# Unread products in TensorE's waits between a recurrent mixer's projection and the first expert

**Profile.** One profiled execution on the slowest core, in us unless ns is written; L12 is line 12 of the kernel. 1 busy time (PEld: TensorE's weight loads), 2 busy tenths in 40 slices (PEclk: granted clock), 3 DMA queues, 4 the chain that ended last, 5 costly groups with the idle time before them and its releaser, 6 DMA issues.

```text
span 1716.0 us, 21522 instructions
## 1 busy us (share of the span) xinstructions
PE 1615.6 (94%) x7661; PEld 1326.7 (77%) x7661; DVE 1391.7 (81%) x1115; ACT 1212.4 (71%) x1112; POOL 223.1 (13%) x154
## 2 busy tenths in 40 slices
PE   4999999997997389999999999999999999999995
PEld 1788888785886368888888888888888888888884
DVE  2777888789424879888898898988888989888896
ACT  3688888885213258778877777787777777877774
POOL 0400000003001300211202102102022021020010
PEclk9999999998998589999999999999999999999998
DMA  9323533434659169999999999999999999999995
GB/s 348 96 86 124 166 123 117 137 122 133 224 182 364 56 247 381 371 392 390 370 405 382 361 410 374 378 404 364 399 386 363 407 381 371 401 375 401 373 361 212
DMA packets 107654, 512.05 MB, mean 298 GB/s; under 512 B 11434, under 2 KB 37704, under 8 KB 56400
## 3 DMA queue, kind: packets, MB, share of 16 engines
q1 hardware_dynamic: 99968, 483.39, 72.3%
q0 software_dynamic: 7632, 27.92, 5.8%
HBM read 479.76 MB, written 31.52 MB: 298 GB/s over the span
## 4 chain that ended last, share of the span: by engine, by line
PE 87%; DVE 8%; SPq 2%; ACT 2%; issue 1%; DMA 0%; POOL 0%; ACTq 0%; DVEq 0%; POOLq 0%
PE psum L1500 14%; PE psum L1508 14%; PE psum L1502 14%; PE psum L1554 6%; PE psum L1561 6%; PE psum L1556 6%; PE psum L1268 5%; PE psum L1269 5%; PE psum L1270 5%; PE psum L1541 2%; PE psum L1376 2%; PE psum L1377 2%; PE psum L1378 2%; SPq L301 1%; DVE act_l L906 1%
## 5 line engine op out<-in xcount | busy, mean ns | idle before, releaser
L1155 DVE TENSOR_TENSOR part_l<-raw,part_h 128x2048 fp32r<-128x2048 f32 x380 | 847.6, 2286 | 58.0 <-ACT part_h L579 57.1
L579 ACT ACTIVATE part_h<-raw 128x2048 fp32r<-128x2048 f32 x384 | 720.7, 1917 | 165.7 <-PE psum L1508 94.8
L1500 PE MATMUL psum<-part_h,xgT_h 128*128 128x512 f32 x1024 | 287.3, 398 | 2.4 <-DVE xgT_l L1216 2.1
L1508 PE MATMUL psum<-part_l,xgT_h 128*128 128x512 f32 x1024 | 281.6, 392 | 0.1
L1502 PE MATMUL psum<-part_h,xgT_l 128*128 128x512 f32 x1024 | 281.7, 392 | 0.0
L1502 PEld LDWEIGHTS psum<-part_h,xgT_l 128*128 128x128 f32 x1024 | 194.1, 190 | 41.3
L1508 PEld LDWEIGHTS psum<-part_l,xgT_h 128*128 128x128 f32 x1024 | 193.3, 189 | 41.7 <-DVE part_l L1155 0.8
L1500 PEld LDWEIGHTS psum<-part_h,xgT_h 128*128 128x128 f32 x1024 | 191.1, 191 | 39.9 <-DVE xgT_l L1216 2.5
L1554 PE MATMUL psum<-part_h,hidT_h 128*128 128x512 f32 x512 | 157.9, 390 | 1.4 <-DVE hidT_l L1167 1.4
L1556 PE MATMUL psum<-part_h,hidT_l 128*128 128x512 f32 x512 | 157.7, 389 | 0.0
L1561 PE MATMUL psum<-part_l,hidT_h 128*128 128x512 f32 x512 | 136.9, 389 | 0.0
(11 more groups left out here) (254 smaller groups left out, 2210.6 us busy)
## 6 DMA issues: line engine op xcount, KB each, us to landing
raw<-in_exp_w_gate_dram SPq DMA_DIRECT2D x128, 1024.0 KB, 7.1
raw<-in_exp_w_up_dram SPq DMA_DIRECT2D x128, 1024.0 KB, 6.8
raw<-in_exp_w_down_dram SPq DMA_DIRECT2D x128, 1024.0 KB, 9.4
ada_piece<-in_ada_w_dram SPq DMA_DIRECT2D x16, 1024.0 KB, 6.3
ada_buf<-in_ada_w_dram SPq DMA_DIRECT2D x8, 1024.0 KB, 12.9
u_raw<-in_a_w_in_dram SPq DMA_DIRECT2D x10, 512.0 KB, 3.8
g_raw<-in_a_w_in_dram SPq DMA_DIRECT2D x10, 512.0 KB, 8.5
y_scr<-y_h POOLq DMA_DIRECT2D x10, 512.0 KB, 3.8
```

The costliest lines, as they stand in the source:

```text
L579: return nc.scalar.activation(dst, src, ACT.Identity)
L1155: v.tensor_tensor(part_l[slot][:], raw[slot][:], part_h[high][:].bitcast(F32), ALU.subtract).then_inc(sem["part_l_ready"], 1)
L1500: mm(dst, xgT_h[slot][:, i, :], wh[:, f, :], start=(i == 0), stop=False)
L1508: last = mm(dst, xgT_h[slot][:, i, :], wl[:, f, :], start=False, stop=(i == CHUNKS - 1))
```

**Starting point.**

| | before |
|---|---|
| time, median of 3 runs | 1716.64 us (1716.53 to 1716.76) |
| the profiled execution's own time | 1717.74 us |
| its span | 1716.0 us |
| PE busy | 1615.6 us (94%) |
| DVE busy | 1391.7 us (81%) |
| ACT busy | 1212.4 us (71%) |
| mean granted TensorE clock | 0.97 |

**Reference program.**

```python
def expert_choice_ffn(h, w_router, w_gate, w_up, w_down):
    bsz, n, dm = h.shape
    cap = CAPACITY_FACTOR * n // N_EXPERTS
    aff = jax.nn.softmax((h @ w_router).astype(jnp.float32), axis=-1)
    gate, idx = lax.top_k(jnp.swapaxes(aff, 1, 2), cap)
    xg = jax.vmap(lambda hb, ib: hb[ib])(h, idx)
    hid = jax.nn.silu(jnp.einsum('becd,edf->becf', xg, w_gate)) * jnp.einsum('becd,edf->becf', xg, w_up)
    y = jnp.einsum('becf,efd->becd', hid, w_down) * gate[..., None].astype(h.dtype)
    return jax.vmap(lambda yb, ib: jnp.zeros((n, dm), yb.dtype).at[ib.reshape(-1)].add(yb.reshape(-1, dm)))(y, idx)
...
x = x + mod[:, 2] * y_lat            # y_lat: the mixer, projected
h = modulate(rms_norm(x, norm_ffn_g[l]), mod[:, 3], mod[:, 4])
x = x + mod[:, 5] * expert_choice_ffn(h, router_w[l], exp_w_gate[l], exp_w_up[l], exp_w_down[l])
```

**Change tried.** Before, between and after the pieces of TensorE's work from the last tile to expert 0, it issues fp32 products of the 128x128 identity with 128 columns of `gate5_row`, written to PSUM bank 0 (bank 3 for the last six). Nobody reads them; bank 0 and bank 3 are written anew with `start=True` by real work later. The first six are issued behind a wait for `gate5_row` and for the residual of tile 6.

```diff
+            def keep_warm(count, b=0):
+                for _ in range(count):
+                    mm(bank(b)[:, 0:P], ident[:], gate5_row[:, 0:P], start=True, stop=True)
+
+            pe.wait_ge(sem["gate5_ready"], 2)
+            pe.wait_ge(sem["gated_done"], 2 * (NT - 1))
+            keep_warm(6)
             turn_tile(NT - 1, 1)
+            keep_warm(4)
             route(NT - 1)
+            keep_warm(6)
...
             last.then_inc(sem["sel_turned"], 1)
+            keep_warm(80)
             pe.wait_ge(sem["top_step"], TOP_STEPS)
             nc.tensor.transpose(bank(4)[:, 0:QUAD], least_wide[:], ident[0:QUAD, 0:QUAD]).then_inc(sem["sel_turned"], 1)
+            keep_warm(3)
...
+            keep_warm(6)
             for e in range(MARKED):
                 find_ids(e)
+                keep_warm(2)
...
             turn_rows(0)
+            keep_warm(6, 3)
             for i in range(CHUNKS):
                 gate_product(0, i, 0, first=True)
```

**Predicted.** Bound by a chain of short dependent VectorE, ScalarE and TensorE steps, with TensorE at half clock there; 5.8 us saved (1.75, 0.95, 1.6, some 1.5) less 0.4 us added gives 5.4 us less: 1711.2 us, range 1708.8 to 1716.5.

**Effect.** Run time stayed within half a per cent, down by 0.27%.

The changed kernel takes 1712.85 us (median of 12 runs, 1711.06 to 1714.26), the kernel before 1716.87 us (12 runs on the same chips, 1716.13 to 1718.53). The ratio is 0.9973, 95% interval 0.9966 to 0.9981: 4.0 us less. A second comparison gave 1713.38 against 1717.60 us, ratio 0.9976 (0.9967 to 0.9985). The profiled execution took 1711.4 us itself, with a span of 1709.7 us, so it is one of the quicker ones, and a ledger of its trace alone gives more than the typical gain.

The account below looks back on a forecast made before the run.

Parts of the forecast that it names:

- a saving of 5.4 us: Whole kernel: 5.8 us saved on the path if the clock stays up, less 0.4 us added by two fillers.
- The last tile's router products: Last tile's router products on TensorE: 3.61 us where the tile before took 1.85, saving 1.75 us.
- The length of a filler: Each unread fp32 product takes 0.23 us at full clock; eighty take 18.5 us inside a 22.49 us wait.
- the feared overrun: Long wait: clock not held, eighty fillers need 37 us against 22.49, kernel near 1732 us; slower by over 0.2%: 0.10.
- If the clock stays up: Last tile to first expert's products: condition that fillers keep TensorE's clock at its upper level, saving 5.8 us.
- the products that count places behind the search: Counting products at 575 us: with the last tile's transposes and those behind the softmax, some 1.5 us saved together.
- the forecast's 0.95 us: First expert's row transposes: 1.82 us against 0.87 us for the same ones later, saving 0.95 us.
- The two fillers ahead of the row transposes: Two fillers behind the last token search, in front of the row transposes, cost 0.4 us.
- forecast to fit: Filler groups other than the eighty and the two ahead of the row transposes fit inside their waits.
- forecast 1.6 us: Expert 0's first products: 3.2 us at half clock, 1.6 us less at the upper level.
- The same dip of the clock inside expert 0 is not touched: Inside expert 0: the clock's dip there stays as before, with no gain booked.

**Why the prediction was right in its time and wrong in two steps.**

The forecast was 1711.2 us with a range of 1708.8 to 1716.5, from a saving of 5.4 us, all of it ahead of expert 0's steady products. Measured were 1712.85 us, 4.0 us less than before: the right way, inside the range, and 1.6 us longer than forecast.

The main cause of the gain is the clock that the first sixteen fillers (unread products, 6, 4 and 6 around the last tile's work) hold while that tile passes. The router products of that tile fell from 3.59 to 1.96 us at a granted clock of 1.00 in place of about 0.5. With these sixteen alone the kernel took 1714.27 us, 3.3 us less than before; with all the others alone it took 1716.25 us, 1.4 us less, which the interval doesn't separate from nothing. In the trace with the sixteen alone the transposes behind the softmax and expert 0's first product both came 2.3 us earlier than on the mean of three traces of before. The remaining 1 us of the 3.3 us lies inside expert 0 (0.8 us lost in its first six chunks, 1.9 us gained behind them), and its cause is open, as told below.

- The last tile's router products: forecast a gain of 1.75 us, measured 1.63. Right. With the small transposes around them the search for each expert's best tokens began 2.2 us earlier on the mean of three traces each, and the transpose that ends it 2.2 us earlier.
- The length of a filler: forecast 0.23 us, measured 18.03 / 80 = 0.225 us. Eighty stayed inside the wait of 22.5 us for that search, so the feared overrun, with a kernel near 1732 us, didn't come.
- "If the clock stays up" was the step that failed. The forecast booked the products that count places behind the search and the first expert's row transposes as quick. But eighty fillers end 4.1 to 5.0 us before the wait does, and with that empty time the clock fell: 0.66 to 0.70 in 570 to 580 us, and the counting took 1.81 us as before. With 100 fillers the clock was 1.00 there and the counting took 1.01 us, in the one trace taken, which points to the empty stretch as the cause. The Trainium skill's page "TensorE: Matmul & The Clock Gate", section "Why this matters for your kernels", says to leave no long idle gaps between TensorE's bursts, since one of them brings the lower level back. By that rule the empty 5 us had to cost the clock, and the trace agrees.
- In the seven token searches behind the counting, where two fillers fill somewhat more than half of each wait, the clock held in one trace of three (1.00 in 580 to 590 us) and not in the others (0.83 and 0.66), and the row transposes took 1.04, 1.85 and 1.91 us. So the forecast's 0.95 us came in one trace of three, and even there it was sized too high: the transposes got 0.9 us shorter, but from their start to the first product it was 3.58 us in place of 4.07, 0.5 us less, because VectorE's and ScalarE's copying and splitting of the rows stand between them. The same page says in Part 1, "What's actually happening", that the clock gate's look at activity is "free-running" and does not start anew with a kernel. Traces of one program that differ as these do agree with it; no run here set that phase.
- The two fillers ahead of the row transposes: forecast as a cost of 0.4 us. The transposes began 0.26 us behind the start of the last token search without them, 0.74 us with them at the upper level and 1.22 to 1.26 us at the lower: a cost of 0.5 to 1.0 us. So these fillers cost twice as much in just the runs in which they failed to hold the clock.
- Together: from the end of the search to the first product the forecast had a gain of about 1.5 us, and the traces show a loss of 0.9 us on the mean (2.2 us ahead becomes 1.3): 0.8 us lost ahead of the row transposes, 0.2 us ahead of the searches, where the three fillers before the counting outlast the wait that they stand in (forecast to fit), and 0.2 us gained behind the transposes. The kernel with the first sixteen alone reached its first product at 46.92 us from the last tile's transposes, the changed one at 47.26 to 48.27. The fillers behind the softmax thus make expert 0 start later. They pay this back in its first six weight chunks, 16.5 us against 17.9 to 18.1: forecast 1.6 us, measured 1.5.
- "The same dip of the clock inside expert 0 is not touched" was the second step that failed. The traces have the stretch from the eighth search to the second expert's row transposes at 30.6 to 30.7 us before and 27.7 to 28.9 us in the changed kernel, 2.6 us less on the mean. It goes with the clock in that stretch (0.78 against 0.82 to 0.88), and the kernels with either half of the fillers have 28.8 and 29.2 us. Why the lower level comes less often there isn't settled. More fillers in its waits raised the clock to 0.95 and left the stretch at 28.35 us, with a wait of 1.00 us for VectorE's splitting on the way.

So the forecast was near partly by luck: a loss of 0.9 us where it had a gain of 1.5, and a gain of 2.6 us further on that it hadn't booked at all. Up to the eighth token search, inside expert 0, where its whole 5.4 us had to be in, the traces show 2.8 us. The three traces of before come from executions of 1717.7 to 1718.4 us, above the medians of 1716.9 and 1717.6, so their ledger of 5.7 us in all (mean spans of 1716.5 and 1710.8 us) is larger than the 4.0 us of the medians. I take the stages from the traces and the size of the gain from the timed runs.

**What to carry to other kernels.**

Fill first the short waits between real products, where a fallen clock makes critical work slow: sixteen products there gave 3.3 us, and about a hundred in the long waits behind gave 1.4 us alone, which the runs don't separate from nothing. See how early a filler block ends. Blocks that ended 3.6 to 5.0 us before their wait did had slow work behind them in all six traces, and the one that reached the wait's end did not; ends in between weren't measured. Put none straight ahead of critical work that could start: two there cost 0.5 to 1.0 us. And read one trace as one draw: two traces of the same program differed by 1.0 us at expert 0's first product, with the clock fallen in one and not in the other.

**What the runs showed of the hardware.**

Near the end of the search VectorE copies the upper half of the best values, and this copy seems to wait for GpSimd. Timelines of DVE and of POOL, kernel before:

```profile
566.66 3.02 DVE L1107 COPY moved<-top_val 64x128 f32<-64x128 f32 x1
```

```profile
551.65 17.95 POOL L516 TENSOR_TENSOR part_l<-raw,part_h 128x2048 fp32r<-128x2048 f32 x4 [112.48 <-ACT part_h L579]
```

The same two of the changed kernel, and then of its second trace:

```profile
564.69 3.36 DVE L1107 COPY moved<-top_val 64x128 f32<-64x128 f32 x1
```

```profile
549.92 18.05 POOL L516 TENSOR_TENSOR part_l<-raw,part_h 128x2048 fp32r<-128x2048 f32 x4 [110.61 <-ACT part_h L579]
```

```profile
565.05 2.89 DVE L1107 COPY moved<-top_val 64x128 f32<-64x128 f32 x1
```

```profile
549.80 18.05 POOL L516 TENSOR_TENSOR part_l<-raw,part_h 128x2048 fp32r<-128x2048 f32 x4 [111.69 <-ACT part_h L579]
```

A similar copy of 32x128 took 0.21 us. In each pair the copy ends just behind GpSimd's splitting: 569.68 and 569.60, 568.05 and 567.97, 567.94 and 567.85 us. It does so in all eleven traces of this case, by 0.07 to 0.09 us. In the second trace the search had begun later, and the copy was shorter by as much, so that the transpose of the least values came at the same 29.86 us. So the end of the search seems to be set by GpSimd. The change moved it, by this reading, because ScalarE, once past the softmax, hands GpSimd its operands earlier: the splitting began 9.40 us behind the start of the last tile's transposes before and 7.52 us in the changed kernel. No run moved the splitting itself, so this is read from coincidences and not from a test. It agrees with the Trainium skill's page "SBUF — State Buffer", section "Who interferes with whom", which says that a VectorE copy in a mode that uses two ports and a GpSimd operation take a shared pair of ports one at a time, the later one blocked until the earlier is done.
